# Prompt attention: the first block of values of each step placed between the two score blocks

## The edit

In each step the values of block `2 * go` are issued after the first of the two score blocks, no longer after the second score block, the transposes and the spread of the maximum. The block `2 * go + 1` stays where it was. No other engine's list is altered, and the same products are made.

```diff
                 for go in range(GOES):
                     if have(n, 1):
                         score(n + 1, 1 - par, 2 * go)
+                    if have(n, 0):
+                        values(n, par, 2 * go)
+                    if have(n, 1):
                         score(n + 1, 1 - par, 2 * go + 1)
                     if have(n, 2) and go < NU:
                         transpose_unit(n + 2, go)
...
                     if have(n, 1) and go == 5:
                         spread_max(n + 1, 1 - par, 0)
                     if have(n, 0):
-                        values(n, par, 2 * go)
                         values(n, par, 2 * go + 1)
```

## What the kernel has to compute

```python
def block(args):
    qblk, i = args
    qpos = i * Q_BLOCK + jnp.arange(Q_BLOCK)
    s = jnp.einsum('bqhd,bkhd->bhqk', qblk, k).astype(jnp.float32) * ATTN_SCALE
    s = jnp.where(kpos[None, :] <= qpos[:, None], s, -jnp.inf)
    p = jax.nn.softmax(s, axis=-1).astype(v.dtype)
    return jnp.einsum('bhqk,bkhd->bqhd', p, v)
```

## Baseline

| what | value |
|---|---|
| median of 3 runs | 1976.11 us (1972.48 to 1979.64) |
| the profiled execution: its time, its span | 1974.61 us, 1972.8 us |
| busy over the span: TensorE products | 1899.6 us (96%) |
| busy over the span: VectorE, ScalarE, GpSimd | 947.2, 738.7, 455.0 us |
| stretch 372 to 509 us (prompt attention): TensorE products | 22.48, 21.20, 21.84, 22.19, 21.87, 22.18 busy of 23, 22, 23, 23, 23, 23 us |
| the same stretch: ScalarE | 15.81, 14.90, 15.14, 15.83, 15.29, 15.71 us |
| granted clock of TensorE in that stretch | 1.00 |

### Profiler output for the unedited kernel

The page is one execution under the profiler, slowest core; times in us unless marked ns, Lnnn a source line. Parts: engine busy times, 40 slices in busy tenths (PEclk is TensorE's granted clock), DMA queues, the critical chain, the costliest instruction groups (busy, mean ns, idle before and its releaser), DMA issues. The chain is left out here.

```text
span 1972.8 us, 36120 instructions
## 1 busy us (share of the span) xinstructions
PE 1899.6 (96%) x12658; PEld 1795.8 (91%) x12658; DVE 947.2 (48%) x1725; ACT 738.7 (37%) x1539; POOL 455.0 (23%) x432
## 2 busy tenths in 40 slices
PE   6999997999899999999998799999999999999998
PEld 5999996777689999999997599999999999999998
DVE  6115134777567777777776733322222222223132
ACT  5111123666566666666665422111111111111111
POOL 3242223333210000000000544222222312122221
PEclk7999998999999999999998699999999999999999
DMA  6122100000222222222232111021111112020203
GB/s 227 44 67 65 22 11 19 1 1 16 57 59 76 73 74 72 73 74 72 74 79 84 43 54 43 28 59 43 43 53 32 53 37 71 14 80 10 76 17 104
DMA packets 182961, 108.55 MB, mean 55 GB/s; under 512 B 52404, under 2 KB 179474, under 8 KB 182628
## 3 DMA queue, kind: packets, MB, share of 16 engines
q1 hardware_dynamic: 182710, 107.21, 19.1%
q10 hardware_dynamic: 174, 0.30, 0.1%
HBM read 97.47 MB, written 10.00 MB: 54 GB/s over the span
## 5 line engine op out<-in xcount | busy, mean ns | idle before, releaser
L2048 PE MATMUL banks<-comb_hi,pageT_hi 128*128 128x272 f32 x1024 | 233.6, 309 | 0.0
L1936 DVE TENSOR_REDUCE k_sums<-k_sq 128x8 f32<-128x512 f32 x256 | 174.3, 681 | 87.0 <-ACT k_sq L1754 86.7
L2048 PE MATMUL banks<-comb_lo,pageT_hi 128*128 128x272 f32 x1024 | 212.3, 288 | 0.0
L2048 PE MATMUL banks<-comb_hi,pageT_lo 128*128 128x272 f32 x1024 | 212.0, 288 | 0.0
L2485 DVE TENSOR_TENSOR xT<-xT,banks 128x1056 f32<-128x1056 f32 x64 | 80.3, 1255 | 274.4 <-PE banks L248 274.4
L1754 ACT ACTIVATE k_sq<-banks 128x512 f32<-128x512 f32 x256 | 152.1, 594 | 139.2 <-PE banks L2048 136.1
L2324 ACT ACTIVATE a_hi<-relu 128x1056 fp32r<-128x1056 f32 x32 | 34.8, 1089 | 388.1 <-DVE relu L2473 388.1
L237 POOL TENSOR_TENSOR w_down_lo<-w_down_raw,w_down_hi 128x512 fp32r<-128x512 f32 x64 | 94.5, 1477 | 344.2 <-ACT w_down_hi L233 344.2
L248 PE MATMUL banks<-hf_hi,w_out_up_hi 128*128 128x352 f32 x768 | 167.0, 326 | 0.0
L2473 DVE SCALAR_TENSOR_TENSOR relu<-banks,ffn_norm_inv 128x1056 f32<-128x1056 f32 x32 | 40.3, 1258 | 263.5 <-PE banks L248 258.1
L248 PE MATMUL banks<-a_lo,w_down_hi 128*128 128x352 f32 x768 | 166.7, 325 | 0.0
(11 more groups left out here) (392 smaller groups left out, 3778.3 us busy)
## 6 DMA issues: line engine op xcount, KB each, us to landing
page_latents<-in_cache_kv_latent SPq DMA_DIRECT2D x256, 128.0 KB, 2.1
w_out_up_raw<-in_w_up SPq DMA_DIRECT2D x32, 512.0 KB, 4.7
w_down_raw<-in_w_down SPq DMA_DIRECT2D x64, 256.0 KB, 2.8
w_in_raw<-in_w_in SPq DMA_DIRECT2D x17, 512.0 KB, 3.9
x_spill<-xT SPq DMA_DIRECT2D x1, 4296.0 KB, 14.1
xT<-x_spill SPq DMA_DIRECT2D x1, 4296.0 KB, 13.8
page_ropes<-in_cache_k_rope SPq DMA_DIRECT2D x256, 16.0 KB, 1.8
w_out_up_raw<-in_w_o SPq DMA_DIRECT2D x8, 512.0 KB, 3.9
```

What stands on the lines that cost most here:

```text
L1936: nc.vector.tensor_reduce(ksum[par][:, j, :], sq[j % 2][:, :].rearrange("p (h c) -> p h c", h=H), AX_X, ALU.add)\
L2048: mm = pe.matmul(banks[:, 2 * (j % 2) + half, 0:WC], x[j % AHEAD][:, k, :], w[par][:, k, half, :], start=k == 0 and a == 0, stop=k == KL - ...
```

## Forecast, written ahead of the run

TensorE was taken to bound prompt attention, standing about one microsecond of the 23 a head takes. Added waits of 9 + 2 + 6 + 4 = 21 us, a little of it overlapping, gave 1995 us, range 1981 to 2008 us.

## On the chip

Run time went up by 1.7%.

The changed kernel takes 2008.44 us (2007.58 to 2009.15), beside 1975.42 us (1972.48 to 1979.64) of the kernel before measured with it: a ratio of 1.0166, with a 95% interval of 1.0146 to 1.0185, or 33 us more. The profiled execution has a time of 2009.15 us and a span of 2007.4 us.

A forecast was written before the change was run, and what follows sets the result against it.

The forecast's parts named there:

- the order of the products costs by its deadlines: Prompt attention: products stay the same, so order can give back only waits; what moves is the deadline of the values.
- the last chunk: Step 0: values wait for ScalarE's copy of this chunk's output, ending at 428.84; TensorE stood 0.94 us before.
- More waiting in step 0: Values waiting for ScalarE's output copy: TensorE stands 2.4 us, 1.5 us more, in six turns, about 9 us.
- a later copy: ScalarE's output copy hangs on the previous turn's last score block, now later: some 0.4 us a turn, 2 us in all.
- The exponentials of steps 1 and 5: Later exponentials in seven turns: step 5 0.8 us each, 6 us; step 1 0.6 us each, 4 us.
- Steps 2 to 4: Steps of each turn said to have about the slack they need; no cost was added for them.
- The sum of the waits: Prompt attention: 9 + 2 (step 0) + 6 (step 5) + 4 (step 1) = 21 us, a little overlapping.
- The chance of a faster kernel: Whole kernel: 0.05 for faster by over 0.3%, beside 0.10 within 0.3% and 0.85 slower.
- the gain it spoke of: Strongest way to a faster kernel: scores copied during values, output copy early enough, 7.4 us of waits go: 1969 us.
- the 6.6 + 0.8 us: TensorE's waits before the values in prompt attention, in all, which the order could give back.
- one more change between scores and values a step: Each step: TensorE's added switch between score and values products, taken as free.

## Review

### Why the prediction was wrong

The main cause of the 33 us: TensorE reaches the values before ScalarE has made them ready. It stands 19.9 us more in the stage (waits before its products 33.8 us, 13.9 before), and the granted clock falls to half behind some of the long waits, which by the records takes another 12.6 us. The runs bear both out: with the change undone in step 0 alone the kernel took 1987.5 us, with only step 0 changed 1991.5 us, with the waits of heads 1 to 7 filled with products 2001.7 us, where the changed kernel takes 2008.4 us and the one before 1975.4 us. The kernel goes through the heads in turns of six steps; in step 0 the values need the exponentials and a bank whose last output ScalarE has copied, in the other steps the exponentials. The forecast was 1995 us, between 1981 and 2008 us.

- That the order of the products costs by its deadlines was right. The values of step 0 wait for the output copy (of the second chunk of queries, as its 384 columns show; the prediction calls it the last chunk), which ended TensorE's idle time 7 times for 18.7 us (3.7 us before); moved ahead of the exponentials on ScalarE, the copy no longer ended any, the clock stayed at 1.00 in six turns (0.93 in the changed kernel), and the kernel took 1993.8 us.
- More waiting in step 0 was put at 1.5 us a turn and 0.4 us for a later copy, in six turns. It measured (15.2 - 3.7) / 6 = 1.9 us a turn: right. Two waits of the step were left out: head 7's, which has no score block ahead, 3.5 us where it had stood 1.5 us for another reason, and head 0's for its first exponentials, 1.5 us instead of 0.2.
- The exponentials of steps 1 and 5 were put at 4 + 6 us and measured 2.8 + 4.1 us; with products filled into the waits of step 0, so that the clock stayed up behind them, step 1 measured 4.8 us. That the exponentials are late because they stand behind the copy of the later score block was right: taken ahead of that copy they were hardly waited for (1.5 us, all in head 0), and the kernel took 2000.7 us. Steps 2 to 4 were held to have enough slack, and no values waited there.
- The sum of the waits, 21 us, was right by its total, 19.9 us, and in part by luck: exponentials put 3.1 us too high and 3.3 us of other waits that went stand against 4.8 us left out for heads 0 and 7.
- The step that failed is the last one, from that sum to the time: "The sum is 9 + 2 + 6 + 4 = 21 us" prices a microsecond of standing as one microsecond. The missing term is the clock, of which the prediction does not speak. The table of before showed 1.00 for the stretch, and I took it for given, but behind waits of 2.3 to 3.0 us in step 0 a score product of 400 columns went from 0.35 to 0.54 us for some 4 to 7 us, in three of six turns. With products in those gaps these turns of 27.4, 28.7 and 28.5 us became 26.2, 26.8 and 26.6 us, and head 0's turn took 27.15 us with a fall behind its wait and 24.36 us without one. In "TensorE: Matmul & The Clock Gate" of the Trainium skill, section "HAM oscillation — how this bites in real kernels", this is told of a loop that waits for loads: each wait throws the engine back to half clock, and the next burst starts slow. The trace agrees for some waits (0.50 granted from 444 to 450 us, behind a wait of 2.94 us) and not for others (behind one of 2.35 us the clock stayed up). By the records the clock takes 12.6 us, which with the 21 us would make 34 us, where 33 us were measured; that is a sum made afterwards. What the runs gave back where they took falls out of these turns is less, 5.0 + 2.8 = 7.8 us, because TensorE then stands longer in later waits: in step 1 it came to stand 0.77 us where it had not stood.
- The chance of a faster kernel was rightly small, but the gain it spoke of was read too large: the 6.6 + 0.8 us counted idle time before weight loads and before products of the same wait. Products alone waited 3.7 + 0.2 us.
- That one more change between scores and values a step is free was neither shown nor refuted, but the records speak against it. In two kernels whose six turns have no fall of the clock, the turns grew by more than the listed waits: with step 0 put back by 12.5 us (148.5 for six turns, before 135.9) with 10.1 us more of waits, and with ScalarE's output copy moved ahead of the exponentials by 15.7 us (151.6) with 13.1 us more. The 2.4 and 2.6 us that are left would be some 0.08 us for each of 30 and 36 added changes, an estimate; no run tried whether the changes are the reason.

What stays open is why head 0's wait of 1.50 us was followed by a fall in five traces and by none in another.

### What to carry to other kernels

On an engine that is 95% busy, what stands between a producer's order and a consumer is slack, not clutter: before moving a consumer forward, read on the producer's list when its input is finished and what is queued ahead of it, for each step of the loop by itself, the first and last turns too. Such a kernel's waits need not show in its busy share: it was 96% before and 95% after, because slow products count as busy time. Price a new wait of TensorE twice, here from 1.5 us on: once as standing, and once as the slower clock that may follow it. If a wait can't be avoided, put independent work of the engine ahead of it, as the transposes had been here.

### What the runs showed of the hardware

A fall of the granted clock is no function of the wait before it alone. Behind head 0's wait of 1.50 us the clock was 0.60 over the next 8 us in one kernel and 1.00 in another that had done the same work up to there; behind step 0's waits it fell after 2.94 and 2.99 us for 6 to 7 us, after one of 2.33 us for about 4 us, and after three others of 2.26, 2.33 and 2.35 us not at all. In other kernels of this case it fell behind waits of 1.70 and 1.81 us in step 0. The fall cost head 0's turn 2.8 us (27.15 and 24.36 us). A fall also hides later waits: at full clock TensorE stood 0.77 us in step 1, which it did not at half clock, so the time that the falls took by the records (8.5 us in three turns) came back only in part (5.0 us).
